# Rotation angles on GpSimd, square root's table at three entries, and filler products in the opening of a three-block kernel

## Chip, core and metric

The kernel runs on one core of one Trainium2 chip. The metric is the device time of one execution in microseconds. Before the change it is 4201.05 us, the median of three runs (4199.03, 4201.05 and 4204.39).

## What is computed

Two transformer blocks of one kind and one block of another work on 1024 tokens of width 1024, all in float32. Only the parts that the change touches are shown.

```python
def first_block(x, c, positions, ...):
    cos, sin = rope_tables(positions)         # angle = position * 10000 ** (-2 i / 64), 32 angles a token
    c_act = jax.nn.silu(c)
    for l in range(2):
        mod = jnp.einsum('bd,dk->bk', c_act, w_ada[l]) + b_ada[l]
        shift1, scale1, gate1, shift2, scale2, gate2 = jnp.split(mod, 6)
        h = rms_norm(x, norm1_g[l]) * (1.0 + scale1) + shift1
        proj = jnp.einsum('bsd,dk->bsk', h, w_in[l])
        ...
def second_block(x, c, ...):
    mod = silu(c) @ w_mod + b_mod
    h = rms_norm_2(x, norm_mix) * (1.0 + sc1) + sh1
    p = h @ w_in
    ...
```

The rotation tables cos and sin are needed in both blocks of the first kind. `rms_norm` divides each token by the root of its mean square plus 1e-6.

## The kernel before, in words

The three blocks run one after the other. Tokens are kept in eight tiles ("rows") of 128 tokens by 1024 values, and features in eight tiles of 128.

**An entry.** Each block begins in the same way (`mix_one` for the first two, `mix_two` for the third). SP issues the loads of rows 0 to 3, then two loads of weights, then rows 4 to 7, then more weights. ScalarE squares a row and sums it (`square_row`, L325), then takes the root of the sum (`root_row`, L332). Square is in the function table that is loaded already; square root is not, so the program has a table load ahead of the first root. VectorE inverts the root (L340) and scales the row by it (L342). TensorE transposes the four scaled rows, eight tiles each (`turn_rows`, L377). ScalarE and VectorE copy the transposed half from PSUM with gain and shift (L388, L399), and TensorE begins the projection with `w_in` (L577 in the first kind of block, L2020 in the second). Later it transposes the other four rows (L355).

**The opening.** The first block has more ahead of its entry (class `Opening`). SP loads `c`, the positions, the constants `con`, two parameter tensors, and then 16 pieces of `w_ada`, 128x1024 each, for the vectors shift1 and scale1 (`Modulation.load`, L201). There are six slots for pieces: piece n is issued once the sum of piece n - 6 is made (semaphore `added`). The loads of x stand behind the 16 pieces in SP's program. ScalarE computes silu of `c` (L270). VectorE first computes the rotation angles, 17 instructions on 128x256 at most (L298 to L311): positions to float, times the frequencies, and for sine and cosine the subtraction of whole turns in three steps and a limit to just under pi. Each instruction waits for the one before it (semaphore `angle`). Then VectorE multiplies each piece by its entry of silu(c) and adds it into an accumulator (`Modulation.add`: L212 for the first piece of a vector, L215 for the seven others). When the eight pieces of a vector are in, TensorE sums over the partitions with eight products by a column of ones (`Modulation.total`, L226; a float32 product is two instructions in the trace). At the end VectorE adds the bias (`keep`, L237), and makes the gain (L951) that the first scaled row stands behind. ScalarE takes sine and cosine (L272, L273) when both angle tensors are limited (`angles_ready`), and only then comes to the rows.

GpSimd (`gpsimd`, POOL) does nothing in the first block until the experts. `keep_awake` (L363) is a helper that is there already and that the experts' stage uses at L1630: it issues products of 128x128 by 128x512 whose result nobody reads.

After the entry TensorE goes through projection, latents and attention; later come the experts (L1583) and, in the third block, its own stages.

Of the kernel before, what the change touches and what calls it, by code (L numbers as in the profile page):

```python
# [18 lines left out]
P = 128  # L19
# [221 lines left out]
class Opening:  # L241
# [4 lines left out]
    def __init__(self, core, a, mod, held, room, sems):  # L246
# [8 lines left out]
        self.red = take(2, QT, ROPE // 2)  # L255

# [18 lines left out]
    def tensor(self, pe):  # L275
        for i in range(len(self.mod.rows)):
            self.mod.total(pe, i, i)
        pe.wait_ge(self.mod.kept, len(self.mod.rows))

    def vector(self, dve):  # L280
        nc, core, mod = self.core.nc, self.core, self.mod
# [5 lines left out]
        pi_below = 3.1415925  # L287
        posf, ang, cyc, red = self.posf, self.ang, self.cyc, self.red
        n = [0]

        def after(ins):

            ins.then_inc(self.angle, 1)
            n[0] += 1
            dve.wait_ge(self.angle, n[0])

        dve.wait_ge(self.pos_loaded, 32)
        after(nc.vector.tensor_copy(posf[:], self.posi[:]))  # L298
        after(nc.vector.tensor_tensor(ang, posf[:].unsqueeze(2).to_broadcast([P, QT, ROPE // 2]),
                                      core.c("freq", ROPE // 2).unsqueeze(1).to_broadcast([P, QT, ROPE // 2]), ALU.mult))  # L300
        for j, shift in enumerate((0.0, 0.25)):

            after(nc.vector.tensor_scalar(cyc, ang, 1.0 / full, shift, ALU.mult, ALU.add))
            after(nc.vector.tensor_scalar(cyc, cyc, magic, None, ALU.add))
            after(nc.vector.tensor_scalar(cyc, cyc, magic, None, ALU.subtract))
            after(nc.vector.scalar_tensor_tensor(red[:, j], cyc, -two_a, ang, ALU.mult, ALU.add))
            after(nc.vector.scalar_tensor_tensor(red[:, j], cyc, -two_b, red[:, j], ALU.mult, ALU.add))
            after(nc.vector.scalar_tensor_tensor(red[:, j], cyc, -two_c, red[:, j], ALU.mult, ALU.add))
# [187 lines left out]
def mix_one(core, ar, a, l, x_in, entry, w_out_landed, mod, opening):  # L496
# [30 lines left out]
    with ExitStack() as held, stage(  # L527
            nc, "gained", "squared", "rooted", "inverted", "normed", "turned", "kept_act", "kept_dve", "produced",
# [5 lines left out]
        (gained, squared, rooted, inverted, normed, turned, kept_act, kept_dve, produced,  # L534
# [14 lines left out]
        with nc.Block() as block:  # L549
            @block.sync  # L550
            def _(sp):
# [1312 lines left out]
def mix_two(core, z, a, x_in, w_out_landed):  # L1864
# [16 lines left out]
    for q in range(KCC):  # L1881
        SHIFT.update({("R", q): 2 + 3 * q, ("K", q): 3 + 3 * q, ("V", q): 4 + 3 * q})
    names = [f"x{t}" for t in range(QT)] + [f"w{i}" for i in range(SLOTS)] + [
        "small_loaded", "sgu_loaded", "blank", "keep_set", "gained", "squared", "rooted", "inverted", "normed", "turned", "kept_act", "kept_dve",
# [10 lines left out]
    with ExitStack() as held, stage(nc, *names) as sems, stage(nc, *chunk_names) as chunk_sems:  # L1895
        x_landed, w_landed = sems[:QT], sems[QT:QT + SLOTS]
        (small_loaded, sgu_loaded, blank, keep_set, gained, squared, rooted, inverted, normed, turned, kept_act, kept_dve,
# [104 lines left out]
        with nc.Block() as block:  # L2002
# [485 lines left out]
            def _(act):  # L2488
                for half in range(NH):
# [1095 lines left out]
```

## Time and profile before

| what | value |
|---|---|
| median of three runs | 4201.05 us (4199.03 to 4204.39) |
| the profiled execution's own time | 4205.73 us |
| its span in the trace | 4203.7 us |
| TensorE (PE) busy | 3926.7 us, 93% |
| VectorE (DVE) busy | 1731.5 us, 41% |
| ScalarE (ACT) busy | 823.6 us, 20% |
| GpSimd (POOL) busy | 365.9 us, 9% |
| granted TensorE clock, mean | 0.976 |
| DMA, mean | 162 GB/s |

The span runs from the first to the last recorded instruction; the time of the profiled execution is 2.0 us more, which lies around it. The span is also the time base of every row below: 0 is its start. Engine shares are of the whole span.

### The profile page before, as it was taken

The page shows a single profiled execution, that of the slowest core. Times are in us where ns is not written, and L with a number is a line of the kernel's source. Part 1 is how long each engine was busy: PE and PEld are TensorE (multiplying, and loading weights), DVE is VectorE, ACT ScalarE, POOL GpSimd, SP SyncE. Part 2 cuts the span into 40 slices and gives each one's busy share as a digit, 9 for nine tenths or more (in the row PEclk, how much of TensorE's full clock was granted, in tenths as well). Part 3 has the DMA queues.
Part 4 walks back from the last instruction along what each step waited for, and adds up shares of the span by engine and source line. Part 5 has one row for each costly group of instructions (what it writes and reads, how often), then busy time and mean ns, then how long its engine had stood idle before and what let it go on. Part 6 is the DMA issues. An engine that isn't in the chain of part 4 may idle for free. (4 is left out here: it accounts for less than half of the span.)

```text
span 4203.7 us, 37618 instructions
## 1 busy us (share of the span) xinstructions
PE 3926.7 (93%) x14996; PEld 1907.6 (45%) x14996; DVE 1731.5 (41%) x2402; ACT 823.6 (20%) x1602; POOL 365.9 (9%) x386
## 2 busy tenths in 40 slices
PE   6989987999999898996999999899988999999998
PEld 3444443444444444442444444344477444444443
DVE  6778532111111488635011111154544253333665
ACT  2144321100100225421101001133243110000000
POOL 0000000000000000000000000000021022222540
PEclk9999998999999999997999999999999999999999
DMA  8210129999996301024999999511000211111454
GB/s 294 75 41 1 46 111 332 362 342 345 357 339 211 116 0 41 1 81 185 340 357 345 346 359 331 166 40 35 16 27 23 80 50 40 50 40 40 175 196 154
DMA packets 236092, 682.23 MB, mean 162 GB/s; under 512 B 16656, under 2 KB 80784, under 8 KB 235920
## 3 DMA queue, kind: packets, MB, share of 16 engines
q1 hardware_dynamic: 226416, 646.27, 42.5%
q0 software_dynamic: 9504, 33.56, 3.3%
q8 instruction: 121, 1.98, 0.2%
q14 instruction: 51, 0.42, 0.0%
HBM read 637.83 MB, written 41.94 MB: 162 GB/s over the span
## 5 line engine op out<-in xcount | busy, mean ns | idle before, releaser
L1583 PE MATMUL ps<-w_ring,h_act 128*128 128x512 f32 x3008 | 1302.0, 593 | 13.4 <-ACT h_act L1678 12.1
L1583 PEld LDWEIGHTS ps<-w_ring,h_act 128*128 128x128 f32 x3008 | 568.1, 190 | 720.2 <-issue 700.5
L1724 DVE SCALAR_TENSOR_TENSOR h_act<-ps,gate,gate_row 128x1024 f32<-128x1024 f32 x30 | 38.5, 1285 | 745.9 <-PE ps L1583 745.9
L3175 PE MATMUL ps<-h_act,arena_two 128*128 128x512 f32 x704 | 313.1, 592 | 1.4 <-DVE h_act L3324 1.4
L905 DVE SCALAR_TENSOR_TENSOR y<-y,par_one 128x1024 f32<-128x1024 f32 x240 | 307.6, 1281 | 3.9
L1666 ACT ACTIVATE h_act<-ps 128x1024 f32<-128x1024 f32 x32 | 32.8, 1025 | 1172.9 <-PE ps L1583 1172.9
L3175 PE MATMUL ps<-arena_two 128*128 128x512 f32 x528 | 237.8, 592 | 0.2 <-DVE arena_two L3324 0.2
L2020 PE MATMUL ps<-h_act,arena_two 128*128 128x512 f32 x544 | 235.1, 592 | 1.2 <-DVE h_act L399 1.0
L577 PE MATMUL ps<-h_act,arena_a 128*128 128x512 f32 x512 | 221.6, 593 | 4.5 <-DVE h_act L399 2.0
L1717 DVE TENSOR_TENSOR h_act<-h_act,ps 128x1024 f32<-128x1024 f32 x32 | 39.1, 1222 | 446.7 <-PE ps L1583 446.7
L3175 PEld LDWEIGHTS ps<-h_act,arena_two 128*128 128x128 f32 x704 | 133.6, 190 | 169.6 <-issue 169.6
L1533 POOL DMA_INDIRECT h_act<-n_rows,idx x32 | 31.2, 976 | 1955.3 <-DVE idx_halves L1710 1269.0
L3268 PE MATMUL ps<-arena_two 128*128 128x512 f32 x362 | 170.9, 596 | 3.4 <-DVE gate_row L3343 3.4
L3343 DVE TENSOR_TENSOR gate_row<-gate_row,ps 128x512 f32<-128x512 f32 x138 | 94.7, 686 | 167.6 <-PE ps L3175 159.5
L2020 PEld LDWEIGHTS ps<-h_act,arena_two 128*128 128x128 f32 x544 | 103.2, 190 | 130.8 <-issue 128.9
L3175 PEld LDWEIGHTS ps<-arena_two 128*128 128x128 f32 x528 | 100.2, 190 | 127.1 <-issue 125.0
L577 PEld LDWEIGHTS ps<-h_act,arena_a 128*128 128x128 f32 x512 | 96.6, 190 | 124.4 <-issue 118.6
L3281 ACT ACTIVATE gate_row<-ps 128x512 f32<-128x512 f32 x26 | 15.5, 597 | 659.6 <-PE ps L3175 418.8
L736 PE MATMUL ps<-arena_a,arena_b 128*128 128x512 f32 x256 | 125.7, 617 | 8.7 <-ACT arena_a L873 8.7
L711 PE MATMUL ps<-arena_b,h_act 128*128 128x512 f32 x256 | 122.3, 600 | 1.8 <-DVE k_rope L1025 1.8
L864 ACT ACTIVATE arena_a<-ps,shift,q_inv 128x1024 f32<-128x1024 f32 x64 | 77.2, 1206 | 209.9 <-DVE shift L1069 209.9
L1168 PE MATMUL ps<-arena_c,h_act 128*128 128x512 f32 x256 | 117.9, 595 | 0.0
(451 smaller groups left out, 4639.8 us busy)
## 6 DMA issues: line engine op xcount, KB each, us to landing
w_ring<-in_w_gate SPq DMA_DIRECT2D x128, 1024.0 KB, 8.6
w_ring<-in_w_up SPq DMA_DIRECT2D x128, 1024.0 KB, 7.0
w_ring<-in_w_down SPq DMA_DIRECT2D x128, 1024.0 KB, 5.3
arena_two<-in_ffn_w_down SPq DMA_DIRECT2D x44, 1024.0 KB, 4.8
w_mod<-in_w_ada SPq DMA_DIRECT2D x48, 512.0 KB, 6.5
w_mod<-in_w_mod SPq DMA_DIRECT2D x48, 512.0 KB, 6.5
arena_two<-in_ffn_w_up SPq DMA_DIRECT2D x22, 1024.0 KB, 5.1
arena_b<-in_w_ada SPq DMA_DIRECT2D x32, 512.0 KB, 4.4
```

Source lines behind the costliest of these rows:

```text
L577: last = nc.tensor.matmul(ps[:, bank + i, :], ar.w_in[:, k, col:col + P], h[:, k, i * HALF:(i + 1) * HALF], start=(k == 0), stop=(k == KD ...
L711: nc.tensor.matmul(ps[:, 2 * (u % 2) + i, :], h[:, m, t * P:(t + 1) * P], kT[:, m, i * HALF:(i + 1) * HALF], start=True, stop=False)
L736: last = nc.tensor.matmul(ps[:, 6 + b % 2, :], v[:, k, m * VD:(m + 1) * VD], probsT[:, b % 2, k, :], start=(k == 0), stop=(k == QT - 1))
L864: nc.scalar.activation(probs[:, u % 2, :], flat(ps[:, b:b + 2, :]), ACT.Exp, bias=shift[:, u:u + 1], scale=q_inv[:, t, m:m + 1], accum_out ...
L905: nc.vector.scalar_tensor_tensor(acc, src, core.p1("conv_w", t * KC + j), acc, ALU.mult, ALU.add).then_inc(tapped, 1)
L1168: last = nc.tensor.matmul(ps[:, 2 * pair_of[t] + i, :], src[:, t * P:(t + 1) * P], ws[:, k, i * HALF:(i + 1) * HALF], start=(k == 0), stop ...
L1583: last = nc.tensor.matmul(ps[:, bank + i, :], lhs[:, k * P:(k + 1) * P], ring[:, c, k % kp, i * HALF:(i + 1) * HALF], start=(k == 0), stop ...
L1717: nc.vector.tensor_tensor(hid, sg, flat(ps[:, 2:4, :]), ALU.mult).then_inc(hid_ready, 1)
L2020: last = nc.tensor.matmul(ps[:, b + i, :], z.ws[:, j % SLOTS, k, :], h[:, k, i * HALF:(i + 1) * HALF], start=(k == 0), stop=(k == KD - 1))
L3175: last = nc.tensor.matmul(ps[:, q % 8, :], left[:, k, :], right[k], start=k == 0, stop=k == KH - 1)
L3268: last = nc.tensor.matmul(ps[:, (7 * n + kind) % 8, :], left, right, start=c == 0, stop=c == n_chunks - 1)
L3343: nc.vector.tensor_tensor(out, left, bank(kind), ALU.add).then_inc(made, 1)
```

## The change

Three things are changed. (1) The rotation angles are computed by GpSimd (`Opening.gpsimd`) in 21 instructions. Where VectorE had a fused multiply-add (`scalar_tensor_tensor`), GpSimd has a multiply into a new tensor `turns` and an add. Each instruction waits for the one before. VectorE starts with the modulation sums; after the tenth piece (`m == KD + 1`) it waits for the 21st count of `angle`, and does the two limits, which release ScalarE's sine and cosine. (2) `load_root_table` computes one square root of a constant on ScalarE, whose result is overwritten later, before the rows of each of the three entries, so that the table load stands there. (3) TensorE waits for `con` at its start, and between the first and the second sum over partitions, when 13 pieces are added, it issues two products of `keep_awake` (four instructions) into bank 7, which is unused.

```diff
@@ class Opening
+        self.craw_room = held.enter_context(nc.sbuf_tensor("turns", [P, QT * ROPE // 2], F32, allow_name_mangling=True))
...
     def tensor(self, pe):
+        pe.wait_ge(self.pos_loaded, 32)
         for i in range(len(self.mod.rows)):
+            if i:
+                pe.wait_ge(self.mod.added, KD * (i + 1) - 3)
+                keep_awake(self.core, 7, 2)
             self.mod.total(pe, i, i)
         pe.wait_ge(self.mod.kept, len(self.mod.rows))
 
-    def vector(self, dve):
+    def gpsimd(self, pool):
...
-        dve.wait_ge(self.pos_loaded, 32)
-        after(nc.vector.tensor_copy(posf[:], self.posi[:]))
+        pool.wait_ge(self.pos_loaded, 32)
+        after(nc.gpsimd.tensor_copy(posf[:], self.posi[:]))
...
         for j, shift in enumerate((0.0, 0.25)):
-            after(nc.vector.tensor_scalar(cyc, ang, 1.0 / full, shift, ALU.mult, ALU.add))
-            after(nc.vector.tensor_scalar(cyc, cyc, magic, None, ALU.add))
-            after(nc.vector.tensor_scalar(cyc, cyc, magic, None, ALU.subtract))
-            after(nc.vector.scalar_tensor_tensor(red[:, j], cyc, -two_a, ang, ALU.mult, ALU.add))
...
+            after(nc.gpsimd.tensor_scalar(cyc, ang, 1.0 / full, shift, ALU.mult, ALU.add))
+            after(nc.gpsimd.tensor_scalar(cyc, cyc, magic, None, ALU.add))
+            after(nc.gpsimd.tensor_scalar(cyc, cyc, magic, None, ALU.subtract))
+            after(nc.gpsimd.tensor_scalar(turns, cyc, -two_a, None, ALU.mult))
+            after(nc.gpsimd.tensor_tensor(red[:, j], ang, turns, ALU.add))
...
             if j:
-                after(nc.vector.tensor_scalar(red[:, j], red[:, j], math.pi / 2, None, ALU.add))
-            nc.vector.tensor_scalar(red[:, j], red[:, j], pi_below, -pi_below, ALU.min, ALU.max).then_inc(self.angles_ready, 1)
+                after(nc.gpsimd.tensor_scalar(red[:, j], red[:, j], math.pi / 2, None, ALU.add))
+
+    def vector(self, dve):
...
+        def limit_angles():
+            dve.wait_ge(self.angle, 21)
+            for j in range(2):
+                nc.vector.tensor_scalar(self.red[:, j], self.red[:, j], pi_below, -pi_below, ALU.min, ALU.max).then_inc(self.angles_ready, 1)
+
         dve.wait_ge(self.c_ready, 1)
         for m in range(mod.n_pieces):
             mod.add(dve, m)
+            if m == KD + 1:
+                limit_angles()
@@
+def load_root_table(core, act, warmed):
+
+    core.nc.scalar.activation(core.squares[:, QT - 1:], core.c("eps"), ACT.Sqrt).then_inc(warmed, 1)
+    act.wait_ge(warmed, 1)
@@ mix_one
+            @block.gpsimd
+            def _(pool):
+                if opening is not None:
+                    opening.gpsimd(pool)
...
                 if opening is not None:
                     opening.scalar(act)
+                load_root_table(core, act, warmed)
@@ mix_two
             @block.scalar
             def _(act):
+                load_root_table(core, act, warmed)
```

## Rows read from the trace of the kernel before

**Rows 1.** Timeline, 5 to 62 us: start, us, engine, line, op, out<-in, [idle before <-releaser].

```profile
5.88 0.17 DVE L298 CAST posf<-posi 128x8 f32<-128x8 int32 x1 [5.88 <-DMA con<-in_con]
...
12.01 0.75 DVE L212 TENSOR_SCALAR h_act<-h_act,cact 128x1024 f32<-128x1024 f32 x1
...
12.87 9.63 DVE L215 SCALAR_TENSOR_TENSOR h_act<-h_act,cact 128x1024 f32<-128x1024 f32 x7
...
23.27 9.62 DVE L215 SCALAR_TENSOR_TENSOR h_act<-h_act,cact 128x1024 f32<-128x1024 f32 x7
...
32.84 1.28 ACT L332 ACT_TABLE_LOAD   x1
...
32.94 3.57 PE L226 MATMUL ps<-con,h_act 128*128 128x1 f32 x16 [6.81 <-DVE h_act L215]
...
38.13 5.36 PE L377 MATMUL ps<-con,arena_b 128*128 128x128 f32 x32 [1.62 <-DVE arena_b L342]
...
43.75 13.97 PE L577 MATMUL ps<-h_act,arena_a 128*128 128x512 f32 x32 [0.26 <-ACT h_act L388]
```

**Rows 2.** DMA issues with us to landing: the piece issued at 3.07 us.

```profile
h_act<-in_w_ada SPq DMA_DIRECT2D x1, 512.0 KB, 5.6
```

**Rows 3.** The same for the piece issued at 5.46 us.

```profile
h_act<-in_w_ada SPq DMA_DIRECT2D x1, 512.0 KB, 9.7
```

**Rows 4.** The same for the last piece, issued at 24.58 us.

```profile
h_act<-in_w_ada SPq DMA_DIRECT2D x1, 512.0 KB, 5.8
```

**Rows 5.** POOL groups by form, whole span: busy, mean ns, idle before.

```profile
L2457 POOL TENSOR_TENSOR arena_two<-con,arena_two 128x384 f32<-128x384 f32 x8 | 6.9, 863 | 6.7 <-DVE arena_two L2859 6.7
...
L2472 POOL MEMSET arena_two<- 128x192 f32 x1 | 0.3, 258 | 332.7 <-PE ps L2064 332.7
```

**Rows 6.** Timeline of DVE and POOL, 3889 to 3899 us.

```profile
3889.88 2.60 DVE L3334 SCALAR_TENSOR_TENSOR arena_two<-arena_two,par_two 128x1024 f32<-128x1024 f32 x2
...
3893.39 2.75 DVE L3334 SCALAR_TENSOR_TENSOR arena_two<-arena_two,par_two 128x1024 f32<-128x1024 f32 x2
3893.63 1.43 POOL L3137 TENSOR_TENSOR arena_two<-arena_two 128x128 f32<-128x128 f32 x1
3895.14 1.32 POOL L3139 TENSOR_TENSOR h_act<-arena_two,h_act 128x128 f32<-128x128 f32 x1
...
3898.27 0.46 POOL L3139 TENSOR_TENSOR h_act<-arena_two,h_act 128x128 f32<-128x128 f32 x1
```

**Rows 7.** Timeline of TensorE at three later places (57, 213 and 654 us).

```profile
57.56 3.66 PE L355 MATMUL ps<-con,arena_b 128*128 128x128 f32 x32
...
213.84 3.63 PE L226 MATMUL ps<-con,arena_b 128*128 128x1 f32 x32
...
654.22 6.24 PE L367 MATMUL ps<-con 128*128 128x512 f32 x8
```

**Rows 8.** Windows: PE, PEld, DVE, ACT, POOL busy (x), granted clock, DMA share, GB/s.

```profile
38.10:41.10 3.00, 2.97 (x14) 3.00 (x15) 2.40 (x5) 0.40 (x3) 0.00 (x0) 1.00 1.04 406
41.30:43.50 2.20, 2.19 (x19) 1.95 (x17) 0.62 (x1) 0.67 (x1) 0.00 (x0) 1.00 1.04 378
```

**Rows 9.** Timeline of the second entry, 1380 to 1395 us.

```profile
1386.01 1.28 ACT L332 ACT_TABLE_LOAD   x1
...
1388.71 5.91 PE L377 MATMUL ps<-con,arena_b 128*128 128x128 f32 x32 [18.05 <-DVE arena_b L342]
1388.87 1.04 ACT L325 ACTIVATE arena_c<-arena_b 128x1024 f32<-128x1024 f32 x1
```

**Rows 10.** DMA issue of row 2 in the second entry, at 1382.45 us, with us to landing.

```profile
arena_b<-x_rows SPq DMA_DIRECT2D x1, 512.0 KB, 6.3
```

**Rows 11.** Timeline of the third entry, 2716 to 2726 us.

```profile
2718.96 6.37 PE L377 MATMUL ps<-con,arena_two 128*128 128x128 f32 x32 [17.87 <-DVE arena_two L342]
2719.12 1.04 ACT L325 ACTIVATE arena_two<-arena_two 128x1024 f32<-128x1024 f32 x1
```

**Rows 12.** DMA issue of row 2 in the third entry, at 2712.63 us, with us to landing.

```profile
arena_two<-x_rows SPq DMA_DIRECT2D x1, 512.0 KB, 6.4
```

More of the change, by code:

```diff
@@ L255, in __init__ @@
         self.red = take(2, QT, ROPE // 2)
+        self.turns = self.craw_room[:].rearrange("p (t n) -> p t n", t=QT)
     def sync(self, sp):
@@ L286, in vector @@
         magic = 1.5 * 2.0 ** 23
[L287 to L288 removed]
+        posf, ang, cyc, red, turns = self.posf, self.ang, self.cyc, self.red, self.turns
         n = [0]
@@ L294, in after @@
             n[0] += 1
-            dve.wait_ge(self.angle, n[0])
-        dve.wait_ge(self.pos_loaded, 32)
-        after(nc.vector.tensor_copy(posf[:], self.posi[:]))
-        after(nc.vector.tensor_tensor(ang, posf[:].unsqueeze(2).to_broadcast([P, QT, ROPE // 2]),
+            pool.wait_ge(self.angle, n[0])
+        pool.wait_ge(self.pos_loaded, 32)
+        after(nc.gpsimd.tensor_copy(posf[:], self.posi[:]))
+        after(nc.gpsimd.tensor_tensor(ang, posf[:].unsqueeze(2).to_broadcast([P, QT, ROPE // 2]),
@@ new lines, in gpsimd @@
+            after(nc.gpsimd.tensor_scalar(cyc, cyc, magic, None, ALU.add))
+            after(nc.gpsimd.tensor_scalar(cyc, cyc, magic, None, ALU.subtract))
+            after(nc.gpsimd.tensor_scalar(turns, cyc, -two_a, None, ALU.mult))
+            after(nc.gpsimd.tensor_tensor(red[:, j], ang, turns, ALU.add))
+            after(nc.gpsimd.tensor_scalar(turns, cyc, -two_b, None, ALU.mult))
+            after(nc.gpsimd.tensor_tensor(red[:, j], red[:, j], turns, ALU.add))
+            after(nc.gpsimd.tensor_scalar(turns, cyc, -two_c, None, ALU.mult))
@@ new lines, in gpsimd @@
+            after(nc.gpsimd.tensor_tensor(red[:, j], red[:, j], turns, ALU.add))
+            if j:
+                after(nc.gpsimd.tensor_scalar(red[:, j], red[:, j], math.pi / 2, None, ALU.add))
+    def vector(self, dve):
+        nc, core, mod = self.core.nc, self.core, self.mod
+        pi_below = 3.1415925
+        def limit_angles():
+            dve.wait_ge(self.angle, 21)
+            for j in range(2):
+                nc.vector.tensor_scalar(self.red[:, j], self.red[:, j], pi_below, -pi_below, ALU.min, ALU.max).then_inc(self.angles_ready, 1)
@@ L527, in mix_one @@
     with ExitStack() as held, stage(
-            nc, "gained", "squared", "rooted", "inverted", "normed", "turned", "kept_act", "kept_dve", "produced",
+            nc, "warmed", "gained", "squared", "rooted", "inverted", "normed", "turned", "kept_act", "kept_dve", "produced",
             "sigmoided", "edged", "gated", "tapped", "lat_made", "lat_squared", "lat_rooted", "lat_inverted", "lat_scaled", "lat_turned",
@@ L533, in mix_one @@
             "probs_ready", "total_inverted", "probs_scaled", "probs_turned", "turned_kept", "out_ready", "out_kept") as sems:
-        (gained, squared, rooted, inverted, normed, turned, kept_act, kept_dve, produced,
+        (warmed, gained, squared, rooted, inverted, normed, turned, kept_act, kept_dve, produced,
          sigmoided, edged, gated, tapped, lat_made, lat_squared, lat_rooted, lat_inverted, lat_scaled, lat_turned,
@@ L1883, in mix_two @@
     names = [f"x{t}" for t in range(QT)] + [f"w{i}" for i in range(SLOTS)] + [
-        "small_loaded", "sgu_loaded", "blank", "keep_set", "gained", "squared", "rooted", "inverted", "normed", "turned", "kept_act", "kept_dve",
+        "warmed", "small_loaded", "sgu_loaded", "blank", "keep_set", "gained", "squared", "rooted", "inverted", "normed", "turned", "kept_act", "kept_dve",
         "lam_step", "mu_ready", "grouped", "xr_kept", "yg_kept", "convolved", "gates_ready", "gates_kept", "decayed", "ratio_ready",
@@ L1896, in mix_two @@
         x_landed, w_landed = sems[:QT], sems[QT:QT + SLOTS]
-        (small_loaded, sgu_loaded, blank, keep_set, gained, squared, rooted, inverted, normed, turned, kept_act, kept_dve,
+        (warmed, small_loaded, sgu_loaded, blank, keep_set, gained, squared, rooted, inverted, normed, turned, kept_act, kept_dve,
          lam_step, mu_ready, grouped, xr_kept, yg_kept, convolved, gates_ready, gates_kept, decayed, ratio_ready,
```

4 lines of the change are left out of this document (1 added, 3 removed).

## The prediction

> **What bounds the kernel now.** The scale first: 0.2% of the time is 8.4 us, about what a measurement of this kernel can tell from no change. Everything touched lies in three short stretches, so the first view is the timeline of the opening [rows 1]. Look for what each engine stands behind. VectorE starts on the angles when `con` has landed (5.88 us), starts on the pieces at 12.01 and goes without a break: 0.86 for the plain one (to 12.87), 9.63 / 7 = 1.38 for each fused one, and the 16 sums end at 23.27 + 9.62 = 32.9. TensorE's second sum over partitions starts right there and takes 3.57, then come bias, gain and the first scaled row, then the transposes at 38.13, and at 43.75 the projection, which runs without a pause. From there on TensorE is the bound, and what the opening gains or loses reaches the end. The DMA issues say that the pieces are not the bound: the first lands at 3.07 + 5.6 = 8.7 [rows 2], the sixth at 5.46 + 9.7 = 15.2 [rows 3], so 1.30 us each, and the last at 24.58 + 5.8 = 30.4 [rows 4], 1.1 us before VectorE begins with it (32.9 - 1.38 = 31.5).
>
> The second and the third entry are bound by a chain: row landed, square, table load, root, scaled row, transposes [rows 9, 11].
>
> TensorE's pace has two levels, though the granted clock reads 1.00 throughout [rows 8]: 14 transposes in the first 3.0 us (0.213 each), 19 in 2.2 us afterwards (0.115). Of the two clock levels, 1.2 and 2.4 GHz, the pace says the lower and then the upper one; before the fall it had stood idle or done products of one column. 32 transposes take 3.66 at the upper level, and so do 32 one-column products (3.63, that is 1.82 for 16) [rows 7]; in the opening they take 5.36, and 3.57 for 16 [rows 1].
>
> **Part 1, the angles on GpSimd.** Removed: VectorE's first 6.1 us. VectorE can now start with the first piece at 8.7. The second lands at 10.0, and after that VectorE's 1.38 is slower than the landing 1.30, so the tenth piece is summed at 10.0 + 9.6 + 0.8 + 1.3 = 21.7. The two limits, from VectorE's own angles (about 0.3 each), cost 0.55 more, and the last six pieces 9.62 - 1.38 = 8.2: sums done at 30.5, 2.4 earlier than now. That holds if GpSimd's 21 instructions are done by 21.7.
>
> Their price: no row has 256 elements a lane. A two-input operation takes 0.46 with 128 elements [rows 6] and 0.86 with 384 [rows 5]: 0.66, between the two. A one-input operation lies between a fill, 0.26 for 192 elements [rows 5], and the two-input one: 0.31 to 0.66; I take 0.45, the middle. The wait for the one before adds 0.08 (from 3893.63 + 1.43 to 3895.14). Alone: one cast 0.2, 7 x 0.74 and 13 x 0.53, together 12.3 us, from 5.9 to 18.2. In time.
>
> But they are not alone. VectorE's fused operation with two inputs in SBUF is what L215 is, and the one stretch that has such operations beside GpSimd shows this [rows 6]: two of them take 2.75 instead of 2.60, and the GpSimd operation takes 1.43 (the next 1.32) instead of 0.46. It starts 0.24 after the first of VectorE's and ends about when a short operation would that began at that one's end (3893.39 + 1.36 + 0.3). So GpSimd gets one operation done for each of VectorE's, however short it is. Then: 7 of the 21 are done before the second piece starts at 10.0; pieces 2 to 9 carry one each, 15; six are left when the tenth sum ends. VectorE is held up by 0.08 each in that row; with twice the elements I take 0.1 for a one-input and 0.34 for a two-input operation (0.27 more to read), together 6 x 0.1 + 2 x 0.34 = 1.3: the tenth sum ends at 23.0. The six left run alone, 3 x 0.74 + 3 x 0.53 = 3.8, and VectorE stands behind them, and behind VectorE the pieces' slots, the issue of pieces, of x and ScalarE's sine and cosine. Limits at 26.8 to 27.4, six pieces, sums done at 35.6: **2.7 later** than now. Ends: with 0.31 and 0.55 per operation one more is done early, five are left (3 x 0.39 + 2 x 0.63 = 2.4) and VectorE is held by 1.0, so +1.0; with 0.86 for each only four are done early, nine are left (9 x 0.94 = 8.5) and VectorE is held by 8 x 0.34 = 2.7, so 21.7 + 2.7 + 8.5 + 0.55 + 8.2 = 41.7, +8.8; without any interference -2.4. I take +2.7, because the rows beside a fused operation are the nearest.
>
> The Trainium skill, SBUF — State Buffer, section "SBUF: two separate sides", goes further: the shared port pair is an exclusive lock against a VectorE operation with two SBUF inputs, and whoever starts first holds it for the whole instruction. The row agrees that GpSimd waits (1.43 against 0.46), but VectorE lost only 0.15 in two. By that rule VectorE would be held for each GpSimd operation whole; what this comes to is worked out from rows as the second rival. The Trainium skill's GPSIMD Engine Reference, section "Architecture", gives about 6 us for the first call of a freshly loaded GpSimd kernel; no row here shows it, and by it the sum would be up to 6 us higher if that load came only after `con`.
>
> **Part 2, the filler products.** They start when 13 pieces are summed, 27.4 + 3 x 1.38 = 31.5. Four instructions of 0.85 at the lower level (8 took 6.24 with the end of them faster [rows 7]) end at 34.9, before the sums: nothing is held up. What they may bring: the second sum over partitions 1.82 instead of 3.57, and the transposes 3.75 instead of 5.36 (not 3.66: the scaled rows come 0.86 apart, so 3 x 0.86, then eight transposes and the last one's way), together -3.35. From the start of dense work to the upper level took 3.3 us in the opening (15.7 transposes at 0.213), 4.5 in the second entry, 5.5 in the third, all worked out from their totals [rows 1, 9, 11], and 5.3 for the filler in the experts [rows 7]. From 31.5 that is 34.8 to 37.0. I take the late end, since there is a gap of 0.7 between filler and sum: 1.4 us of the sum stay slow, so -1.1 - 1.6 = **-2.7**; ends 0 (one-column products don't keep the clock up) and -3.35. The wait for `con` at TensorE's start costs nothing, it landed at 5.88.
>
> **Part 3, the root's table.** In the opening the 1.28 us at 32.84 end before the bias is added, and the first scaled row waits for the gain [rows 1]: 0. The new load stands behind the cosine, from 28.2 to 29.8, and x stands behind the pieces in SP's queue, so no row of it is there much before 30. In the second entry the first root comes 1.28 earlier, and so do the transposes, 1387.4. But row 2 lands at 1382.45 + 6.3 = 1388.75 [rows 10] and was squared at 1388.87 [rows 9]: it can gain 0.12 only, the rest of the table's time goes into a wait for the DMA. The last row is scaled at 1392.6 as before. What is left is that TensorE starts earlier and is at the upper level for the last row: with 4.5 us again, 1392.6 + 0.91 + 0.25 = 1393.7 against 1394.6, **-0.8**, shaded a little; ends 0 (the level rises too late) and -1.28. The third entry is the same with row 2 at 2719.03 [rows 12] and squared at 2719.12 [rows 11]: 2724.3 against 2725.3, **-1.0**.
>
> **Sum.** +2.7 - 2.7 - 0.8 - 1.0 = -1.8. The profiled execution (4205.73, 2.0 around its span) is 4.7 above the median of the runs; off the median it gives 4199.2.
>
> **Rivals.**
> - *GpSimd finishes in time.* Its one-input operations may not collide with VectorE; the rows show only two-input ones, and 13 of the 21 have one. Then the sums end at 30.5 and VectorE never waits: -2.4 - 3.0 - 1.8 = -7.2, 4193.9. Against it stands the 1.43.
> - *Slower: the angles hold VectorE for whole operations and the clock stays low.* Each of eight GpSimd operations holds the next piece for itself less the gap of 0.09 (1.38 a piece, of which 1.29 work), 6 x 0.36 + 2 x 0.57 = 3.3: tenth sum at 25.0, sums at 37.6, +4.7. One-column products have not raised the pace in the opening before (the transposes after them began slow), so nothing comes back there. +4.7 - 1.8 = +2.9, 4204.0; with 0.86 for each operation the holding is 8 x 0.77 = 6.2 and the stall 8.5, +12.3 - 1.8 = +10.5. It decides, with the clock low, from sums that end 1.8 later than now, and with the clock woken from 4.5 later. The 0.15 in two speaks against the holding.
> - *The tables bring nothing*, because the DMA wait takes the whole of it and the level rises at the same moment as before: +1.8 on each of the above.
>
> **How the numbers follow.** My forecast 0.50, in time 0.27, slower 0.18, anything else 0.05. The forecast's own ends reach from 1.0 - 3.35 - 2.5 = -4.9 to 8.8 - 0 - 0 = +8.8, the far end only if every price is at its worst; 4193.0 to 4205.0 takes in the first rival and the second at its own price. Faster by over 0.2% (under 4192.6) needs the first rival with all of the clock and the tables, and some luck: 0.10. Slower by over 0.2% needs a far end of the second or of my own: 0.04. All else lies within 0.2%: 0.86.
>
> **What would show it.** On GpSimd 21 instructions from 5.9 us, of 0.4 to 0.7 before 8.7 and around 1.4 beside the fused sums; on VectorE an idle stretch of some 3.8 us at L215's eleventh piece, released by POOL; sums ending at 35.6; the 16 one-column products in 2.0 to 2.5; transposes in 3.8. In the second and third entry no table load between square and root, and row 2's square released by the DMA. I am wrong if VectorE goes through its pieces without that idle stretch, or if GpSimd finishes more than one operation per piece.

## The result, and the profile after

| | before | after |
|---|---|---|
| median | 4202.5 us (4199.0 to 4204.4, 10 runs) | **4209.8 us** (4206.0 to 4214.3, 10 runs) |
| ratio, 95% interval | | 1.0017 [1.001, 1.0025] |
| the profiled execution | 4205.7 (3.2 above its median) | 4206.4 (3.4 below its median) |
| sums done, TensorE's second sum starts | 32.9 | 38.1 |
| projection of the first block starts | 43.75 | 49.90 |
| stage start to projection, second / third entry | 13.29 / 13.81 | 12.85 / 12.73 |

The three runs of before shown ahead are among its ten. The kernel is 7.3 us slower, just within 0.2%, on the other side of the forecast (4199.2) and outside its range (4193 to 4205). The two profiled executions differ by 0.7 only, as one is a high run of its kernel and the other a low one: the traces show where stages begin and end, but not the whole difference. Gains and losses below are in us against the kernel before; a ratio of the times stands beside each, with its 95% interval. The ratio is not that of the two medians, so the two can differ by a few us.

GpSimd and VectorE in the opening, from the timeline of the changed kernel (start, us, engine, line, operation, [idle before <- releaser]):

```profile
5.86 0.19 POOL L303 CAST posf<-posi 128x8 f32<-128x8 int32 x1 [5.42 <-DMA con<-in_con]
6.13 0.62 POOL L304 TENSOR_TENSOR y<-posf,con 128x256 f32<-128x256 f32 x1
6.84 0.41 POOL L308 TENSOR_SCALAR y<-y 128x256 f32<-128x256 f32 x1
7.33 0.87 POOL L309 TENSOR_SCALAR y<-y 128x256 f32<-128x256 f32 x1
...
9.21 1.18 POOL L311 TENSOR_SCALAR turns<-y 128x256 f32<-128x256 f32 x1
10.47 1.29 POOL L312 TENSOR_TENSOR y<-y,turns 128x256 f32<-128x256 f32 x1
...
21.47 1.77 POOL L310 TENSOR_SCALAR y<-y 128x256 f32<-128x256 f32 x1
23.32 0.85 POOL L311 TENSOR_SCALAR turns<-y 128x256 f32<-128x256 f32 x1
24.26 0.72 POOL L312 TENSOR_TENSOR y<-y,turns 128x256 f32<-128x256 f32 x1
...
28.55 0.85 POOL L318 TENSOR_SCALAR y<-y 128x256 f32<-128x256 f32 x1
```

```profile
8.71 0.97 DVE L212 TENSOR_SCALAR h_act<-h_act,cact 128x1024 f32<-128x1024 f32 x1 [8.71 <-DMA h_act<-in_w_ada]
9.90 10.44 DVE L215 SCALAR_TENSOR_TENSOR h_act<-h_act,cact 128x1024 f32<-128x1024 f32 x7 [0.22 <-DMA h_act<-in_w_ada]
...
21.24 1.28 DVE L215 SCALAR_TENSOR_TENSOR h_act<-h_act,cact 128x1024 f32<-128x1024 f32 x1
29.43 0.50 DVE L327 TENSOR_SCALAR y<-y 128x256 f32<-128x256 f32 x2 [6.91 <-POOL y L318]
29.84 8.22 DVE L215 SCALAR_TENSOR_TENSOR h_act<-h_act,cact 128x1024 f32<-128x1024 f32 x6
```

Read the first column of POOL beside that of DVE. Five of the 21 instructions are done before VectorE's second piece at 9.90 (a sixth, L311 at 9.21, runs across that moment). Eight more go one beside each fused sum (1.2 to 2.1 us each), and seven are left when the tenth sum ends at 22.52. They run alone from 23.32 to 29.40, and VectorE stands idle for 6.91, released by POOL. The six sums behind that end at 38.06, 5.2 later than in [rows 1].

TensorE (same columns):

```profile
33.95 3.78 PE L393 MATMUL ps<-con 128*128 128x512 f32 x4 [9.93 <-DVE h_act L215]
38.12 3.58 PE L226 MATMUL ps<-con,h_act 128*128 128x1 f32 x16 [0.38 <-DVE h_act L215]
43.31 6.62 PE L403 MATMUL ps<-con,arena_b 128*128 128x128 f32 x32 [1.62 <-DVE arena_b L368]
49.90 0.67 PE L608 MATMUL ps<-h_act,arena_a 128*128 128x512 f32 x1
```

The filler ran for 3.78 us, yet the one-column products behind it took 3.58 (before: 3.57), and the transposes 6.62 instead of 5.36.

The second entry, ScalarE and TensorE, answers to [rows 9, 10]:

```profile
1386.90 1.28 ACT L350 ACT_TABLE_LOAD   x1 [24.82 <-PEq L130]
...
1390.24 1.06 ACT L344 ACTIVATE arena_c<-arena_b 128x1024 f32<-128x1024 f32 x1 [1.84 <-DMA arena_b<-x_rows]
...
1394.52 1.06 ACT L344 ACTIVATE arena_c<-arena_b 128x1024 f32<-128x1024 f32 x1 [1.44 <-DMA arena_b<-x_rows]
```

```profile
1392.83 3.68 PE L403 MATMUL ps<-con,arena_b 128*128 128x128 f32 x16 [16.69 <-DVE arena_b L368]
1397.04 2.46 PE L403 MATMUL ps<-con,arena_b 128*128 128x128 f32 x16 [0.53 <-DVE arena_b L368]
```

The table is loaded before the first row has landed, and row 2's square now waits 1.44 for its DMA: most of the 1.28 turned into that wait, and 0.44 is left. (Row 2 also came later: its square starts 7.62 us after the stage's start, before it was 7.28.) In the third entry row 2 waits 0.82, and 1.08 is left.

So the trace explains +6.15 in the opening (5.2 by the sums, 1.0 by the transposes) and -1.5 by the tables: +4.6 of the +7.3.

### The profile page after: what moved, and what is told of

Its sections match the earlier page's. It is cut to its first block and busy times, and to the rows that moved or that the text cites. A ratio compares the mean times of both kernels' runs of the same rounds, so it can differ in the third digit from the quotient of the medians.

```text
span 4204.3 us, 37640 instructions
## 1 busy us (share of the span) xinstructions
PE 3930.8 (93%) x15000; PEld 1911.8 (45%) x15000; DVE 1726.9 (41%) x2387; ACT 823.0 (20%) x1605; POOL 388.2 (9%) x407
```

## The experiments

All medians are of 10 or 11 runs, each beside 21 to 33 runs of the kernel before on the same chip.

**Parts alone.** The angles alone (the changed kernel without filler and early tables):

```diff
-        pe.wait_ge(self.pos_loaded, 32)
...
-                pe.wait_ge(self.mod.added, KD * (i + 1) - 3)
-                keep_awake(self.core, 7, 2)
...
-                load_root_table(core, act, warmed)
```

> The change without filler products and without the early table loads: only the angles go to GpSimd. Theory A (GpSimd gets one operation done beside each fused sum, and VectorE then waits for the rest at the tenth piece): VectorE idle 6 to 7.5 us at the limits, sums over the pieces done at 37.5 to 38.5 instead of 32.9, projection begins 4.5 to 6 later than the 43.75 of before, time +5 us (+3 to +8). Rival B (the loss comes from the filler products, which leave TensorE slow for the transposes): transposes in 5.4 as before and time within 2 us of before.

Measured 4209.9 against 4204.7, **+5.3**, 1.0016 [1.0006, 1.0025]. The stall is the same 6.91, the sums are done at 38.4, the projection begins at 50.02. This part alone costs 5.3 of the 7.3.

The tables alone, on the kernel before:

```diff
@@ mix_one and mix_two, scalar
+                load_root_table(core, act, warmed)
```

> The kernel before with nothing but the early table load of the root at the three entries. Theory A (the DMA wait for row 2 takes most of it): the projection begins 0.3 to 1.2 us earlier after the start of the second and the third entry, nothing in the opening, time -1.5 us (-3 to 0). Rival B (what is gained at an entry changes where TensorE's pace rises and falls later, and the median moves by several us up): +3 or more.

Measured -2.1, 0.9995 [0.9986, 1.0004]; second and third entry 12.79 and 12.51 against 13.29 and 13.81. As forecast in size, too small for the interval.

The filler alone, on the kernel before:

```diff
+        pe.wait_ge(self.pos_loaded, 32)
...
+                pe.wait_ge(self.mod.added, KD * (i + 1) - 3)
+                keep_awake(self.core, 7, 2)
```

> The kernel before with nothing but the filler products (after 13 pieces) and TensorE's wait for the constants. Theory A (four filler instructions do not raise the pace over the one-column products): filler about 3.8 us, the second 16 one-column products about 3.6 as before, transposes 5 to 6.8, projection begins within 1.3 us of 43.75, time within 2 us of before. Rival B (they work when the sums are not late): one-column products in 1.8 to 2.5 and transposes in 3.8, projection begins 2.5 to 3.4 earlier, time -3 us.

Measured +2.5, 1.0005 [0.9996, 1.0014]. The filler ran at 29.04 for 3.78, the sum after it took 3.57, the transposes 5.13, the projection began at 43.80 (before 43.75): nothing gained. The median lost 2.5 that the opening doesn't show, less than its interval can tell from nothing.

The angles back on VectorE (the vector function of before), tables and filler kept:

```diff
-            after(nc.gpsimd.tensor_scalar(cyc, ang, 1.0 / full, shift, ALU.mult, ALU.add))
+            after(nc.vector.tensor_scalar(cyc, ang, 1.0 / full, shift, ALU.mult, ALU.add))
```

> The changed kernel with the angles back on VectorE, 17 instructions ahead of the sums; tables and filler kept. Theory A (the angles carry the whole loss): sums done at 32.9 as before, time -1.5 us against before (-4 to +1), so 6 to 9 us less than the changed kernel. Rival B (something else of the change costs): still +3 us or more over before.

Measured +6.4, 1.0013 [1.0004, 1.0022], a miss. Without the stall the opening is 1.3 longer than before, the tables give 1.4: about 0 should have come. That made the filler suspect.

**The stall.** The limits behind the sixteenth piece:

```diff
-            if m == KD + 1:
+            if m == 2 * KD - 1:
```

> The changed kernel with the two limits behind the sixteenth piece instead of the tenth, so that VectorE does not wait for GpSimd in between. Theory A (it is the stall at the tenth piece): VectorE's 6.9 us idle is gone, the fused sums take 1.4 to 1.6 each beside GpSimd, sums done at 31.5 to 33 instead of 38.1, projection begins at 43 to 46 instead of 49.9, time 4 to 7 us less than the changed kernel, within 3 of before. Rival B (GpSimd's operations hold VectorE as a whole): sums after 35.

The stall is gone, and what was late next shows on VectorE:

```profile
21.70 10.16 DVE L215 SCALAR_TENSOR_TENSOR h_act<-h_act,cact 128x1024 f32<-128x1024 f32 x7
33.42 0.50 DVE L327 TENSOR_SCALAR y<-y 128x256 f32<-128x256 f32 x2 [1.56 <-POOL y L318]
...
37.80 0.16 DVE L366 RECIPROCAL squares<-squares 128x1 f32<-128x1 f32 x1 [2.78 <-ACT squares L358]
```

The sums are done at 31.9 although they take 10.16 instead of 9.62, but GpSimd, one instruction a sum, is ready only at 33.4, ScalarE's sine and cosine and the table come then, and the first row waits 2.78 for its root. Projection at 44.18. The median was +5.3 all the same, 1.0013 [1.0004, 1.0022]: again more than the opening.

The one-operation forms written as two-operation forms (the same values). Two of the eleven lines:

```diff
-            after(nc.gpsimd.tensor_scalar(cyc, cyc, magic, None, ALU.add))
+            after(nc.gpsimd.tensor_scalar(cyc, cyc, magic, 0.0, ALU.add, ALU.add))
...
-            after(nc.gpsimd.tensor_scalar(turns, cyc, -two_a, None, ALU.mult))
+            after(nc.gpsimd.tensor_scalar(turns, cyc, -two_a, 0.0, ALU.mult, ALU.add))
```

> The changed kernel with each one-operation tensor_scalar on GpSimd written with a second operation that adds 0.0. Theory A (the form with two operations takes 0.41 us at 256 elements where the form with one takes 0.85, as the first and the third instruction of the chain showed): the operations alone take 0.4, those beside a fused sum 1.2 to 1.4 instead of 1.7, still one per sum; six left at the tenth piece, stall 3.7 to 4.5 instead of 6.9; projection begins 2 to 3.5 us earlier than 49.9; time 2 to 3 us less than the changed kernel. Rival B (the 0.85 is the wait for a port or for the queue, not the form): no difference.

Timeline, GpSimd:

```profile
7.60 1.08 POOL L309 TENSOR_SCALAR y<-y 128x256 f32<-128x256 f32 x1
...
23.48 0.41 POOL L311 TENSOR_SCALAR turns<-y 128x256 f32<-128x256 f32 x1
23.97 0.72 POOL L312 TENSOR_TENSOR y<-y,turns 128x256 f32<-128x256 f32 x1
...
27.37 1.07 POOL L318 TENSOR_SCALAR y<-y 128x256 f32<-128x256 f32 x1
```

It is not the number of operations that makes the 0.41. A multiplication with an addition behind it (L311) takes 0.41 alone, where the multiplication by itself took 0.85. An addition with a second addition behind it (L309 before the first piece, L318 after the tenth sum) takes 1.08 and 1.07 alone, and took 0.85 to 0.87 as one operation. Beside the sums the rewritten instructions take 1.0 to 1.5, so still one a sum; seven were left, the stall fell to 6.01 only. The projection began at 45.98, 3.9 earlier than in the changed kernel: the stall gave 0.9 of it, the sum over partitions 1.6 and the transposes 1.6 (`con` landed 0.3 later). The pace of these two is the matter of the next part. The median was +9.1, 1.0022 [1.0012, 1.0031], where 2 to 3 us less than the changed kernel was forecast: a miss, and 8 us more than the opening and the tables explain. No run here tells why this kernel is the slowest by its ratio.

**The clock.** The filler twice as long, on the kernel before:

```diff
+        pe.wait_ge(self.pos_loaded, 32)
...
+                pe.wait_ge(self.mod.added, KD * (i + 1) - 5)
+                keep_awake(self.core, 7, 4)
```

> The kernel before with four filler products (eight instructions) from the eleventh piece on, nothing else. Theory A (a filler of 3.8 us is too short to raise TensorE's pace, one of 6 to 7 us raises it): filler 5.5 to 6.9 us, the one-column products in 1.8 to 2.5, transposes in 3.7 to 5.4. Rival B (one-column products and the gaps around them let the pace fall again): one-column products at the upper pace or not, the transposes start slow and take over 5, projection begins no earlier than 43.5, time as before.

TensorE:

```profile
26.25 6.56 PE L371 MATMUL ps<-con 128*128 128x512 f32 x8
33.13 1.95 PE L226 MATMUL ps<-con,h_act 128*128 128x1 f32 x16 [0.33 <-DVE h_act L215]
36.70 6.41 PE L381 MATMUL ps<-con,arena_b 128*128 128x128 f32 x32 [1.62 <-DVE arena_b L346]
```

and the windows (us, busy time of each engine, granted clock, DMA):

```profile
26.00:35.00 9.00, 8.67 (x26) 4.61 (x26) 6.63 (x7) 2.28 (x3) 0.00 (x0) 1.00 1.00 387
35.00:36.00 1.00, 0.08 (x1) 0.00 (x0) 0.73 (x6) 0.99 (x3) 0.00 (x0) 0.73 1.11 325
36.00:42.00 6.00, 5.30 (x25) 5.33 (x26) 3.31 (x7) 3.46 (x9) 0.00 (x0) 0.50 1.10 355
```

The pace did rise: the sum took 1.95 instead of 3.57. But behind it, after 16 one-column products and 1.6 us of waiting, the granted clock is 0.50 for the transposes, which took 6.41. The sum's 1.6 went back: projection at 43.29, 0.5 earlier. Measured +3.5, 1.0008 [0.9999, 1.0017].

**Another way.** The angles stay on VectorE, the sine's ahead of the pieces and the cosine's while TensorE makes the second sum; sine and cosine later, tables early, no filler:

```diff
+        reduce(0, 0.0)
         dve.wait_ge(self.c_ready, 1)
...
+        mod.keep(dve, 0, 0)
+        reduce(1, 0.25)
+        mod.keep(dve, 1, 1)
```

> No angles on GpSimd: VectorE computes the sine's angles before the first piece has landed (5.9 to 9.1 us) and the cosine's while TensorE sums the second vector over the partitions; ScalarE takes sine and cosine ahead of the second half's copies; early table loads kept, no filler. Theory A (VectorE's own idle stretches hold the angles for nothing): sums done at 30.0 to 30.8, cosine's angles done before the sum over partitions is, projection begins at 41 to 42.5 instead of 43.75, time 3 to 5 us less than before. Rival B (the pieces then are bound by their landing, or ScalarE's rows are late): sums after 31.5 or the first scaled row released by ScalarE, time within 1.5 us of before.

> The version with the sine's angles on VectorE ahead of the pieces, the cosine's behind them, early tables, and no filler, as it measured -2.0 (0.9993 [0.9984, 1.0002]) in an earlier call. Its opening is 1.3 shorter and its tables give 1.5: -1.5 to -3.5, ratio 0.9992 to 0.9997. If it is at 1.0000 or above, the earlier -2.0 was chance.

VectorE goes without a break from 10.64 to 30.66 (9.63 and 9.62 for the fused sums), and the cosine's instructions stand from 30.65 to 33.62, beside TensorE's 3.57. Projection at 42.49 in the first and 40.87 in the second profile of the same kernel; 1.2 of that lies in the transposes, which took 6.53 and 5.34. Measured **-2.0**, 0.9993 [0.9984, 1.0002], and **-1.6**, 0.9996 [0.9987, 1.0005]. Both times under before, both intervals reach past 1. Together with the tables alone it has the lowest medians against before, but a gain of this size is not shown.

**What the filler costs.** In four kernels: moved to TensorE's start, where it is idle, on the kernel before; left out of the changed kernel; left out of the limits-last kernel; added, longer, to the split one:

```diff
@@ before, filler at the start
+        pe.wait_ge(self.pos_loaded, 32)
+        keep_awake(self.core, 7, 2)
@@ changed kernel, and the same in limits last
-        pe.wait_ge(self.pos_loaded, 32)
...
-                pe.wait_ge(self.mod.added, KD * (i + 1) - 3)
-                keep_awake(self.core, 7, 2)
@@ split
+        pe.wait_ge(self.pos_loaded, 32)
...
+                pe.wait_ge(self.mod.added, KD * (i + 1) - 5)
+                keep_awake(self.core, 7, 4)
             self.mod.total(pe, i, i)
+        keep_awake(self.core, 7, 1)
```

> The kernel before, with the same four filler products, but as TensorE's first work, once con has landed (5.9 us), when it is idle and nothing waits for it. Theory A (what the kernels with filler lose lies in the clock around the second sum over partitions and the transposes): here nothing changes, sums done at 32.9, projection at 43.8, median within 1 us of before, ratio 1.0000. Rival B (four more products change something that has nothing to do with where they stand, such as where TensorE's later instructions are fetched): median 3 to 6 us above before, ratio 1.0007 to 1.0014, with the opening unchanged.

> The changed kernel without its filler products: angles on GpSimd and tables loaded early. Theory A (the filler costs nothing and brings nothing in the changed kernel): opening as in the changed kernel, projection 5.5 to 6.2 later than before, tables give back 1.5, so +4 to +5 us, 4207 to 4208 against 4203. Theory B (kernels with filler products run 3 to 6 us longer than their opening says): the changed kernel measured +7.3, so this one comes out 3 us or more under it, +2 to +4.5.

> The kernel with the two limits behind the sixteenth piece, now without filler products: the pair to the earlier run with them, which measured +5.3 where its opening explained about 0. Sums done at 31.9, second sum over partitions slow (3.57), first scaled row about 37.8, projection about 44.2, tables -1.0 to -1.5 in the later entries. Theory B (kernels with filler run 3 to 6 us longer than their opening explains): 4201 to 4203, ratio 0.9995 to 1.0001. Theory A (that run was only a high one): as with the filler, 4206 to 4208, ratio 1.0008 to 1.0013.

> The version with the sine's angles on VectorE ahead of the pieces and the cosine's behind them (4201.2 measured, sums done at 30.7, transposes 35.9 to 42.4), with four filler products from the eleventh piece on and one more between the second sum over partitions and the transposes. If the clock is what is left in the opening: sum over partitions 1.95 in place of 3.57, transposes in 4.5 to 5.2 in place of 6.5, projection at 40 to 41, 1.5 to 2.5 earlier than without, and the median at 4199 to 4200. If filler products cost time elsewhere: the opening is as short in the profile, but the median is 4203 or more.

At the start, where nobody waits for it: **+3.8**, 1.001 [1.0001, 1.0019], with the projection at 43.98. The changed kernel without filler: **+2.5**, 1.0008 [0.9999, 1.0017], where it has +7.3 with it. Limits last without filler: -1.0, 1.0001 [0.9992, 1.001], where it has +5.3 with it. The split kernel with filler: 0.0, 0.9998 [0.9989, 1.0007], though its opening is the shortest (sum 2.28, transposes 5.30, projection at 40.69). All four medians came out on the side of the theory that the filler costs time outside the opening; each interval alone is too wide to decide it.

The split kernel also tries what the long filler left open: a product between the sum over partitions and the transposes. Its windows (columns as before):

```profile
29.50:32.50 3.00, 2.28 (x16) 2.19 (x16) 2.81 (x8) 2.94 (x7) 0.00 (x0) 0.86 1.02 393
33.30:35.10 1.80, 1.80 (x2) 0.64 (x3) 1.69 (x7) 1.63 (x4) 0.00 (x0) 0.50 1.22 290
35.10:38.00 2.90, 2.90 (x15) 2.87 (x14) 1.89 (x5) 0.00 (x0) 0.00 (x0) 0.50 1.08 379
```

The clock falls already during the one-column products (0.86), and stays at 0.50 through the product put behind them and the first transposes. The transposes took 5.30, as without any filler (5.34).

Next, the same number of instructions without the work, first at the start of the kernel before, then in the filler's place in the changed one; and four times the work:

```diff
-        keep_awake(self.core, 7, 2)
+        for _ in range(2):
+            self.core.nc.tensor.matmul(self.core.ps[:, 7, 0:1], self.core.c("ident", P), self.core.con[:, 0:1], start=True, stop=True)
```

> The kernel before, with two products of one column each (four instructions in the trace, as many as the filler) as TensorE's first work after con, in place of the filler that measured +3.8 there. Count (four more instructions cost 3 to 5 us, whatever they do): ratio 1.0007 to 1.0012 again. Work (what they do costs it, by the clock that the chip grants afterwards): nothing to pay, within 1.5 us of before, ratio 0.9997 to 1.0003. The opening of the profile is as before in either case.

> The changed kernel whole, with two products of one column (four instructions) where its two filler products stand. Same number of instructions as the changed kernel, opening 6 longer than before, tables -1.5. Count: as the changed kernel, +7, ratio 1.0015 to 1.0019. Work: as the changed kernel without filler, which measured +2.5 and whose opening and tables explain +4.2: +2.5 to +4.5, ratio 1.0006 to 1.0011.

> The kernel before, with eight filler products (sixteen instructions, some 11 us of work from 5.9 us on, done before the first sum over partitions at 22.9) as TensorE's first work. Work: at least what the two did (+3.8), up to four times it, ratio 1.001 to 1.003. Count: sixteen instructions in place of four, in between +3.8 and anything, but not 0. If it is within 1.5 us of before, both fall, and the +3.8 of the two was chance.

Two one-column products at the start: **+8.8**, 1.0013 [1.0004, 1.0022]. In the filler's place: **+8.9**, 1.0019 [1.001, 1.0029], like the filler. Sixteen long instructions: +3.1, 1.0003 [0.9994, 1.0012]. So the cost doesn't need the work. Where does it go? The waits of TensorE in the third block's chunk stage (many small products, from about 3050 us on), in a stretch of 24 us that starts 108 us into it (engine, tile, line, <- releaser: us in total, times, longest), of the changed kernel and of the one without filler:

```profile
PE ps L2208 <- issue: 1.7, 1, 1.7
PE ps L2159 <- DVE arena_two L2897: 1.1, 1, 1.1
PE ps L2197 <- DVE arena_two L2866: 0.9, 2, 0.5
```

```profile
PE ps L2155 <- DVE arena_two L2893: 1.2, 1, 1.2
PE ps L2193 <- DVE arena_two L2862: 0.9, 2, 0.5
PE ps L2184 <- DVE h_act L2927: 0.4, 1, 0.4
```

"issue" is idle time for which the profile has no releaser. The stretch has one such gap of 1.1 to 2.2 us in all eleven profiles of kernels with filler or its substitute so far, and none in the seven without. What follows it is in the windows of the two (3170 and 3168 us):

```profile
3170.00:3180.00 10.00, 7.41 (x175) 6.72 (x179) 3.46 (x8) 2.83 (x7) 1.62 (x2) 0.83 0.01 3
```

```profile
3168.00:3178.00 10.00, 8.59 (x260) 7.41 (x258) 4.38 (x10) 5.15 (x13) 3.60 (x4) 1.00 0.02 6
```

With the gap the clock falls to 0.83 here (to 0.74 in the kernel with two one-column products at the start), without it it stays at 1.00. The same holds in all eighteen profiles: in the 11 us from 121 us into the stage the granted clock is 0.53 to 0.87 in the eleven with the gap, and 1.00 in the seven without.

From GpSimd's first `tensor_tensor` of the stage to the feed-forward's entry the changed kernel takes 326.4 us, the one without filler 323.0, the one with the two products at the start 332.3. Over the eighteen profiles the stage takes 324.9 to 332.3 with extra instructions, 328.9 on average, and 321.7 to 329.3 without, 324.5 on average: 4.4 us more. From there to the end all take the same (827.9 to 828.8). But the groups overlap: the kernel before, with nothing inserted, took 329.3, more than the changed kernel. It has a gap of 3.1 elsewhere in the stage.

Is it the position in the program? The same two products behind that place, and a shift by sixty-four instructions at the start:

```diff
@@ second_half, TensorE, after the last output product
+                for _ in range(2):
+                    nc.tensor.matmul(ps[:, 7, 0:1], core.c("ident", P), core.con[:, 0:1], start=True, stop=True)
@@ Opening, tensor
+        pe.wait_ge(self.pos_loaded, 32)
+        for _ in range(32):
+            self.core.nc.tensor.matmul(self.core.ps[:, 7, 0:1], self.core.c("ident", P), self.core.con[:, 0:1], start=True, stop=True)
```

> The kernel before with the two one-column products (four instructions) in the third block's second half, at about 3430 us, behind the stretch in question and no longer in the first block. Position: the instructions up to there stand where they stood, so no wait for issue at offset 108 to 132 of the chunk stage, chunk stage (to the feed-forward's entry) 322 to 329, median within 2 us of before, ratio 0.9996 to 1.0004. Rival (any four more instructions, wherever): +4 to +9, ratio 1.001 or more.

> The kernel before with thirty-two one-column products (sixty-four instructions) as TensorE's first work. Position: the waits for issue stand at other instructions; if the place is shifted by a whole block of the program they come back to where they were in before, and the time with them (within 2 us); if not, there are waits of 1 to 3 us elsewhere in the chunk stage and the time is 2 to 9 above before. Count: sixteen times the four instructions of the run that measured +8.8 would cost far more than 9. Nothing of it in the opening: 64 short instructions from 5.9 us are done long before the first sum over partitions at 22.9.

Behind it: +1.7, 1.0002 [0.9993, 1.0011]. Sixty-four instructions: +2.1 by the medians, 0.9996 [0.9987, 1.0005]. So "the more, the worse" doesn't hold. "Any four more instructions, wherever" was to cost 4 to 9; the late kernel's median is below that, but its interval reaches 1.0011 and doesn't rule out its lower end. Position fits the times. It doesn't fit the profiles: the late kernel's profiled execution was its highest run (4210.8), its chunk stage took 332.0, and it has a gap of 0.7 in that stretch, at another line (L2127), with the clock at 0.69 behind it, though nothing was inserted ahead of it. Sixty-four instructions have no gap there and a clock of 1.00, but a gap of 2.1 some 60 us earlier, where before has its 3.1, and a stage of 328.6.

## Why the prediction was wrong

**The opening, part 1.** The mechanism was right: one GpSimd instruction for each fused sum, VectorE idle at its eleventh piece behind POOL, the sums later than before. The failed step is the price of a one-input operation. "A one-input operation lies between a fill ... and the two-input one: 0.31 to 0.66; I take 0.45": the two that multiply and add take 0.41, but eleven of the thirteen have one operation and take 0.85 alone, above my upper bound for them of 0.66, and as much as the 0.86 of my far end. So 5 instead of 7 were done before the second piece, and 7 instead of 6 were left, at 0.81 and 0.93 from start to start instead of 0.74 and 0.53: a stall of 6.9 instead of 3.8. Sums at 38.06 instead of 35.6, +5.2 instead of +2.7. The holding of VectorE was sized well: its first seven fused sums took 10.44 instead of 9.63, and the tenth ended at 22.5, forecast 23.0. The prediction had worked out this side too, its own far end of +8.8 with 0.86 for each operation, and then left it outside the stated range.

The slower rival's mechanism did not come: had each instruction held VectorE whole, the tenth sum would have ended at 25.0. By the lock that the Trainium skill describes (SBUF — State Buffer, section "SBUF: two separate sides") GpSimd and VectorE keep each other out for whole instructions; the trace agrees for GpSimd, whose 0.41 became 1.26, and not for VectorE, which lost 0.1 a sum. Of the 6 us for a first call that the Trainium skill gives (GPSIMD Engine Reference, section "Architecture", under "Instruction dispatch") the trace shows nothing: L303 started at 5.86, when `con` had landed, and took 0.19.

**Part 2, -2.7 forecast.** "From 31.5 that is 34.8 to 37.0": here the filler started at 33.95, and the pace had not risen when the sum ended at 41.70; the same in two more profiles with filler in its place (filler alone, angles back). Where it had risen (limits last, two-operation form, twice as long) the sum took 1.95 and gained 1.6, where 1.1 was counted on, but the transposes started at 0.50 of the clock again. So two steps failed, the time until the pace rises and, where it does rise, the end at 0 that I wrote down and did not take: one-column products and the wait behind them don't keep the clock up. Of the -2.7 nothing came. The transposes alone vary between 5.3 and 6.5 in the eight profiles with nothing inserted in the opening (6.53 and 5.34 in two of one kernel), so the +1.0 there can't be laid to the change.

**Part 3, -1.8 forecast, -1.5 in the traces,** with the DMA wait where it was expected: right, though the interval of the tables alone reaches past 1.

**What no step had.** "They start when 13 pieces are summed ... nothing is held up" costed the four instructions by what they do in their place. By eight pairs that differ in the filler or in its one-column substitute (changed 4.8, limits last 6.3, angles back 8.5, split 1.8, substitute in place 6.4, filler alone 2.5, at the start 3.8, substitute at the start 8.8) they cost 5.4 us on average, all of one sign. By the ratios instead of the medians the same eight give 4.3, and the chunk stage is 4.4 longer in the profiles. The intervals of single kernels are 7 us wide, four of the pairs set kernels of different chips side by side (each against before on its own chip), two share their twin without filler, and the split pair differs by ten instructions, not four; so the mean says more than any pair, and 4 to 5 is its size at best. Outside the pairs, eight and sixteen long instructions (+3.5, +3.1), sixty-four (+2.1) and the late four (+1.7) all have intervals that reach 1.

Shown: that there is a cost (with filler or two one-column products at the start of the kernel before, both intervals lie above 1), that one-column products have it as well as long ones, and that the profiles with it have a gap of 1 to 2 us and a lower clock behind it in the third block. Argued: that the gap is where TensorE's instructions come in late, by their position in the program. The profile names no releaser, and the late kernel's 0.7 speaks against a clean rule. Untested: each of these kernels but the late one also has TensorE's wait for `con` at its start, and no run has the wait alone; sixty-four instructions with the same wait, ratio 0.9996, speak against it. The cause of the gaps stays open.

The account by medians: angles +5.3, tables -2.1, four instructions +5 make +8, measured +7.3; with the filler alone's own +2.5 in place of the 5 it is +5.7. By the forecast's terms: sums 2.5 more, filler 2.7 not gained, transposes 1.0, tables 0.3 less gained make 6.5 of the 9.1 between -1.8 and +7.3; the rest is the four instructions, less the spread of executions.

## What to carry to other kernels

Before work is moved to GpSimd beside VectorE's two-input operations, count instructions and not time: one got through per VectorE instruction here, and what was left became a stall. Rewriting the instructions in a form that is quicker alone took only 0.9 of the 6.9 us stall away; fewer instructions were not tried. Leaving the work on the vector engine and splitting it, so that half lies behind another engine's wait, did better here. Filler ahead of one-column products bought nothing for the dense work behind them: over such products and a wait the pace was lost again, and one more product just ahead of the transposes did not bring it back. In a kernel this near its bound a few inserted instructions can move the time by 4 to 5 us far from their place; test an edit against a twin with the same number of instructions before its mechanism is believed or doubted.

## What was not expected of the hardware

- GpSimd's `tensor_scalar` on 128x256 float32 took 0.85 us with one operation, 0.41 with a multiplication and an addition, and 1.07 with two additions; `tensor_tensor` took 0.72 (0.62 once).
- Beside fused sums all of them took 1.0 to 2.1, whatever they took alone.
- TensorE had gaps with no releaser, 1.8 to 5.4 us a profile, all of them in the chunk stage of the third block; where they stood changed with the instructions inserted in the first.
- The granted clock reads 1.00 before the pace first rises, and 0.50 in the same place once it has risen and fallen (36 to 42 us with the long filler), at the same pace of transposes: the column is to be read beside the durations.
